# Hybrid decoder layer: x is transposed before its norm, the norm's two factors are applied later

**Profiler page.** How to read it: one execution, slowest core, us unless ns; L and a number is a source line. 1 busy time by engine, 2 the same in 40 slices (tenths; PEclk the granted TensorE clock), 3 DMA queues, 4 the chain that set the end, 5 groups by cost and what they waited for, 6 DMA issues and landing times.

```text
span 1112.9 us, 15704 instructions
## 1 busy us (share of the span) xinstructions
PE 1055.9 (95%) x5257; PEld 866.3 (78%) x5257; DVE 861.1 (77%) x1238; ACT 724.7 (65%) x956; POOL 135.9 (12%) x158
## 2 busy tenths in 40 slices
PE   3999999999888899999999999999999999999995
PEld 2888777777667688888888888888888888888872
DVE  5411266661998877768999999999999999999996
ACT  6312366652887622235887888888788888878863
POOL 1000000011000100002151211112121111212010
PEclk8999999999999899999999999999999999999998
DMA  7121111100040374466989999999999999999798
GB/s 244 54 76 39 38 38 38 38 1 1 2 154 1 100 266 152 152 241 272 395 349 409 406 390 380 390 377 386 386 379 387 378 387 382 393 383 376 287 387 313
DMA packets 58793, 273.32 MB, mean 246 GB/s; under 512 B 13088, under 2 KB 23488, under 8 KB 38272
## 3 DMA queue, kind: packets, MB, share of 16 engines
q1 hardware_dynamic: 49264, 255.20, 59.7%
q0 software_dynamic: 9344, 17.06, 4.1%
q10 hardware_dynamic: 144, 0.52, 0.1%
HBM read 255.97 MB, written 33.55 MB: 260 GB/s over the span
## 4 chain that ended last, share of the span: by engine, by line
PE 60%; DVE 4%; DMA 1%; ACT 1%; issue 0%; SPq 0%; DVEq 0%; POOLq 0%; ACTq 0%
PE ps_moe L69 18%; PE ps_moe L71 18%; PE ps_moe L73 18%; PE ps_moe L1495 2%; PE ps_moe L1540 1%; PE ps_moe L1278 1%; DVE w_lo L1460 1%; DVE qkvT L2002 1%; DVE wout_lo L1062 1%; PE ps_moe L1268 1%; DMA y_second<-y_d 0%; DMA y_d<-y_sb,entries 0%; PE ps_moe L1291 0%; PE ps_moe L1261 0%; PE ps_moe L1982 0%
## 5 line engine op out<-in xcount | busy, mean ns | idle before, releaser
L1460 DVE TENSOR_TENSOR w_lo<-qkvT,w_hi 128x1024 fp32r<-128x1024 f32 x192 | 223.9, 1225 | 3.0 <-ACT w_hi L1456 0.6
L1456 ACT ACTIVATE w_hi<-qkvT 128x1024 fp32r<-128x1024 f32 x192 | 192.5, 1057 | 13.3 <-PE ps_moe L73 13.3
L69 PE MATMUL ps_moe<-w_hi,x_hi 128*128 128x512 f32 x520 | 163.6, 396 | 1.2 <-DVE x_lo L1513 1.1
L71 PE MATMUL ps_moe<-w_lo,x_hi 128*128 128x512 f32 x520 | 160.9, 391 | 0.0
L73 PE MATMUL ps_moe<-w_hi,x_lo 128*128 128x512 f32 x520 | 160.4, 390 | 0.0
L1460 DVE TENSOR_TENSOR w_lo<-gate_up,w_hi 128x1024 fp32r<-128x1024 f32 x128 | 148.2, 1226 | 2.1 <-ACT w_hi L1456 0.4
L1456 ACT ACTIVATE w_hi<-gate_up 128x1024 fp32r<-128x1024 f32 x128 | 126.5, 1056 | 4.9 <-PE ps_moe L73 4.9
L73 PEld LDWEIGHTS ps_moe<-w_hi,x_lo 128*128 128x128 f32 x520 | 97.6, 188 | 21.1
L71 PEld LDWEIGHTS ps_moe<-w_lo,x_hi 128*128 128x128 f32 x520 | 97.6, 188 | 21.0
L69 PEld LDWEIGHTS ps_moe<-w_hi,x_hi 128*128 128x128 f32 x520 | 95.1, 188 | 19.5 <-DVE x_lo L1513 1.3
L69 PE MATMUL ps_proj<-hT_hi,k_parts 128*128 128x512 f32 x256 | 84.4, 401 | 1.6 <-DVE hT_lo L356 1.6
(11 more groups left out here) (269 smaller groups left out, 1838.2 us busy)
## 6 DMA issues: line engine op xcount, KB each, us to landing
qkvT<-in_w_exp_gate SPq DMA_DIRECT2D x32, 1024.0 KB, 8.6
qkvT<-in_w_exp_up SPq DMA_DIRECT2D x32, 1024.0 KB, 15.4
gate_up<-in_w_exp_gate SPq DMA_DIRECT2D x32, 1024.0 KB, 8.7
gate_up<-in_w_exp_up SPq DMA_DIRECT2D x32, 1024.0 KB, 15.4
qkvT<-in_w_exp_down SPq DMA_DIRECT2D x16, 2048.0 KB, 15.4
down<-in_w_exp_down SPq DMA_DIRECT2D x16, 2048.0 KB, 15.4
w_raw<-in_w_in SPq DMA_DIRECT2D x10, 1024.0 KB, 5.2
hn_d<-qkvT SPq DMA_DIRECT2D x16, 512.0 KB, 3.7
```

The lines of the kernel that those rows point to most:

```text
L69: nc_mm(o, lh, rh[h], start=start, stop=False)
L71: nc_mm(o, lh, rl[h], start=False, stop=False)
L1456: act.activation(two(w_hi, r), raw_unit(u, par), ACT.Copy).then_inc(q.split_high, 1)
L1460: dve.tensor_tensor(two(w_lo, r), raw_unit(u, par), two(w_hi, r).bitcast(F32), ALU.subtract).then_inc(q.split_low, 1)
```

**Timings so far.**

- median of 3 runs: 1114.28 us
- span of the profiled execution: 1112.9 us
- TensorE (PE) busy: 1055.9 us, 95%
- VectorE (DVE) busy: 861.1 us, 77%
- ScalarE (ACT) busy: 724.7 us, 65%
- GpSimd (POOL) busy: 135.9 us, 12%
- chain that ended last: PE 60%, DVE 4%, DMA 1%, ACT 1% of the span

**Reference program.**

```python
def rms_norm(x, w, eps=NORM_EPS):
    y = x * lax.rsqrt(jnp.mean(x * x, axis=-1, keepdims=True) + eps)
    return y * w

hn = rms_norm(x, mix_norm_w[l])          # x: (1, 1024, 1024) float32
proj = hn @ w_in[l]                      # w_in: 1024 x 2560, columns [q | k | v | lru_x | lru_gate]
q, k, v, xr, gr = jnp.split(proj, splits, axis=-1)
att = diff_attention(q, k, v, lam)       # 4 heads, causal, ALiBi; then a norm of each head
rnn = rglru_branch(xr, gr, ...)          # conv of 4 taps, two gates, a linear recurrence, times gelu(gr)
x = x + jnp.concatenate([att, rnn], axis=-1) @ w_out[l]
hn = rms_norm(x, ffn_norm_w[l])
x = x + hier_moe(hn, ...)                # 32 experts, top 1 of 4 groups, top 2 in it
return rms_norm(x, final_norm_w)
```

**Change tried.** x tiles are all asked for at once, each with a semaphore of its own; the first block of w_in (for column tiles 1 and 2) is asked for behind the first x tile. TensorE transposes raw x, four token tiles of one 128-row block k of D at a time (512 tokens), into four PSUM banks in turn. The norm weight is a scalar for each partition (`norm_col`) of the copy to `hT_hi` and of the subtraction to `hT_lo`. The squares are summed beside this; one Sqrt and one reciprocal give all tokens' factors, eight small VectorE operations put them on diagonals, eight matmuls with a matrix of ones spread them over the partitions, and ScalarE copies that out as `root_rows`. Each of the 16 column tiles is then taken out of PSUM by VectorE as a product with `root_rows`; for v, where tokens are partitions, ScalarE scales by `stat[:, 2]`.

```diff
--- before.py
+++ after.py
@@ -122,18 +122,21 @@
         rows = sb("rows", [32, P])
         chan = sb("chan", [P, 32])
         soft = sb("soft", [P, 8, CT])
-        stat = sb("stat", [P, 3, TT])
+        stat = persist["token_stat"]
         eps = sb("eps", [P, 1])
         ps = [ctx.enter_context(nc.psum_tensor(f"ps_proj{n}", [P, 2, HALF], F32)) for n in range(2)]
         ps_t = [ctx.enter_context(nc.psum_tensor(f"ps_turn{n}", [P, 2, HALF], F32)) for n in range(2)]
-        junk, xn_sb, norm_w = tmp[0:2], tmp[2:4], tmp[4]
-        x_sb = lambda n: qkvT[:, span(n, 1)].rearrange("p o n -> p (o n)")
+        norm_col = sb("norm_col", [P, KT])
+        junk, norm_rows = tmp[0:2], tmp[4][0:KT, 0:P]
+        ones, root_rows, root_diag = qkvT[:, 10, 0:P], qkvT[:, 11], qkvT[:, 9].rearrange("p (t n) -> p t n", n=P)
+        turn_banks = [ps_t[n][:, a] for n in range(2) for a in range(2)]
+        x_sb = lambda n: qkvT[:, n]
         conv_x, r_sb, i_sb, a_sb, t_sb = tmp
 
         rows_in = sem("rows_in")
-        norm_w_in = sem("norm_w_in")
+        norm_in = sem("norm_in")
         gates_in = sem("gates_in")
-        x_in = [sem(f"x_in{n}") for n in range(2)]
+        x_in = [sem(f"x_in{n}") for n in range(TT)]
         w_in = [sem(f"w_in{n}") for n in range(2)]
         consts = sem("consts")
         bias_own = sem("bias_own")
...
@@ -176,26 +183,21 @@
 
         @block.sync
         def _(sp):
-            for c in range(2):
-                sp.dma_start(x_sb(c), io["x"][0][c * P:(c + 1) * P, :]).then_inc(x_in[c], 16)
             def load(col, n, c):
 
                 sp.wait_ge(w_free, n)
                 sp.dma_start(w_raw[:, c], w_cols[:, :, bass.ds(col, 2 * P)]).then_inc(w_in[c], 16)
 
-            for i in range(1, TT // 2):
-                for c in range(2):
-
-                    sp.wait_ge(x_in[c], i * 16)
-                    sp.dma_start(x_sb(i * 2 + c), io["x"][0][bass.ds(i * (2 * P) + c * P, P), :]).then_inc(x_in[c], 16)
-                if i == 1:
+            for n in range(TT):
+                sp.dma_start(x_sb(n), io["x"][0][n * P:(n + 1) * P, :]).then_inc(x_in[n], 16)
+                if n == 0:
                     load(4 * HALF, 1, 0)
+            load(4 * HALF + 2 * P, 2, 1)
             for src, at, n in ((io["conv_w"], 0, 16), (io["conv_b"], 16, 4), (io["b_rgate"], 20, 4),
                                (io["b_igate"], 24, 4), (io["lru_lambda"], 28, 4)):
                 flat = src.rearrange("l w (t p) -> (l w t) p", p=P) if n == 16 else \
                     src.rearrange("l (t p) -> (l t) p", p=P)
                 sp.dma_start(rows[at:at + n, :], flat).then_inc(rows_in, 16)
-            load(4 * HALF + 2 * P, 2, 1)
             for n, name in enumerate(("lambda_q1", "lambda_k1", "lambda_q2", "lambda_k2")):
                 sp.dma_start(persist["lam_in"][:, n, :], io[name][0].partition_broadcast(P)).then_inc(persist["lam_loaded"], 16)
             for c in range(2):
...
@@ -239,22 +242,19 @@
         @block.scalar
         def _(act):
             link = Link(act, act_own)
-            act.dma_start(norm_w[:, :], io["mix_norm_w"][0].partition_broadcast(P)).then_inc(norm_w_in, 16)
-            act.wait_ge(ident0, 3)
+            act.dma_start(norm_rows, io["mix_norm_w"][0].rearrange("(k p) -> k p", p=P)).then_inc(norm_in, 16)
+            act.wait_ge(ident0, 4)
 
             link(act.activation(stat[:, 1, 0:1], eps[:, 0:1], ACT.Sqrt))
 
-            def square(i, c):
-                act.wait_ge(x_in[c], i * 16 + 16)
-                link(act.activation(junk[c][:, :], x_sb(i * 2 + c), ACT.Square,
-                                    accum_out=stat[:, 0, span(i * 2 + c, 1)]))
-                act.activation(stat[:, 1, span(i * 2 + c, 1)], stat[:, 0, span(i * 2 + c, 1)], ACT.Sqrt,
-                               bias=eps[:, 0:1], scale=1.0 / D).then_inc(root_ready, 1)
-
-            def high(i, c):
-                act.wait_ge(turned, i * 2 + (c + 3))
-                act.activation(hT_hi[:, :, span(i * 2 * P + c * P, P)],
-                               ps_t[c][:, :, :].rearrange("p a (k n) -> p (a k) n", n=P), ACT.Copy).then_inc(hi_out, 1)
+            def square(n):
+                act.wait_ge(x_in[n], 16)
+                link(act.activation(junk[n % 2][:, :], x_sb(n), ACT.Square, accum_out=stat[:, 0, n:n + 1]))
+
+            def high(half, k):
+                act.wait_ge(turned, half * KT + k + 1)
+                act.activation(hT_hi[:, k, half * HALF:(half + 1) * HALF], turn_banks[k % 4], ACT.Copy,
+                               scale=norm_col[:, k:k + 1]).then_inc(hi_out, 1)
 
             def split_high(n, c):
 
@@ -263,10 +263,6 @@
                 act.wait_ge(proj_done, n[0] + 1)
                 act.activation(w_hi[:, c % 2], w_raw[:, c // 2, :, (c % 2) * P:(c % 2 + 1) * P],
                                ACT.Copy).then_inc(w_hi_ready, 1)
-
-            def evacuate(n, dst, c):
-                act.wait_ge(proj_done, n + 3)
-                act.activation(dst, ps[c % 2][:, :, :].rearrange("p a n -> p (a n)"), ACT.Copy).then_inc(proj_out, 1)
 
             def gates(i, c):
 
@@ -284,20 +280,28 @@
                 act.activation(mixT[:, bass.ds(t, 1)], mixT[:, bass.ds(t, 1)], ACT.Gelu_apprx_tanh).then_inc(gelu_ready, 1)
 
 
-            square(0, 0)
-            square(0, 1)
-            for n in range(TT):
-                if n + 2 < TT:
-                    square((n + 2) // 2, n % 2)
-                high(n // 2, n % 2)
-                if n in (2, 4):
-                    split_high((n // 2 - 1, 16), n // 2 - 1)
+            square(0)
+            for c in range(2):
+                split_high((c, 16), c)
+            square(1)
+            square(2)
+            act.wait_ge(norm_ready, 1)
+            for half in range(2):
+                for k in range(KT):
+                    high(half, k)
+                if half == 0:
+                    for n in range(3, 6):
+                        square(n)
+            for n in range(6, TT):
+                square(n)
+            act.activation(stat[:, 1, :], stat[:, 0, :], ACT.Sqrt, bias=eps[:, 0:1], scale=1.0 / D).then_inc(root_ready, 1)
+            act.wait_ge(root_spread, 1)
+            act.activation(root_rows, ps_t[1][:, :, :].rearrange("p a n -> p (a n)"), ACT.Copy).then_inc(root_rows_ready, 1)
             act.wait_ge(chan_ready, 2)
             act.activation(soft[:, 2, :], soft[:, 1, :], ACT.Exp, scale=-1.0).then_inc(exp_ready, 1)
             for tile in range(8):
                 if tile:
                     split_high((tile + 1, 16 * ((tile + 1) // 4 + 1)), (tile + 1) % 4)
-                evacuate(tile, mixT[:, tile], tile % 4)
             for i in range(2):
                 for c in range(4):
                     tile = 8 + i * 4 + c
@@ -315,13 +319,13 @@
                         act.wait_ge(proj_out, 10)
                     if c % 2 == 1:
                         gates(i, c)
-                    evacuate(tile, qkvT[:, tile - 8], c)
             for j in range(TT):
                 act.wait_ge(proj_done, j + 19)
-                act.activation(v_nat[:, j], ps[j % 2][:, (j // 2) % 2], ACT.Copy).then_inc(proj_out, 1)
+                act.activation(v_nat[:, j], ps[j % 2][:, (j // 2) % 2], ACT.Copy, scale=stat[:, 2, j:j + 1]).then_inc(proj_out, 1)
                 if j == 0:
 
                     act.wait_ge(lru_done, CT + 1)
+                    act.wait_ge(proj_out, 16)
                     act.activation(q_parts[:, 0, 0], qkvT[:, 0], ACT.Copy).then_inc(hi_out, 1)
                     act.activation(k_parts[:, 0, 0], qkvT[:, 4], ACT.Copy).then_inc(hi_out, 1)
                     act.wait_ge(lam_sums, 2)
@@ -341,22 +345,16 @@
 
             dve.sem_inc(w_free, 2)
             dve.sem_inc(lru_done, 1)
-            def scale(i, c):
-                dve.wait_ge(root_ready, i * 2 + (c + 1))
-                link(dve.reciprocal(stat[:, 2, span(i * 2 + c, 1)], stat[:, 1, span(i * 2 + c, 1)]))
-
-                dve.wait_ge(turned, i * 2 + (c + 1))
-                dve.scalar_tensor_tensor(out=xn_sb[c][:, :], in0=x_sb(i * 2 + c),
-                                         scalar=stat[:, 2, span(i * 2 + c, 1)],
-                                         in1=norm_w[:, :], op0=ALU.mult, op1=ALU.mult).then_inc(xn_ready, 1)
-
-            def low(i, c):
-                dve.wait_ge(hi_out, i * 2 + (c + 1))
-                at = span(i * 2 * P + c * P, P)
-                dve.tensor_tensor(hT_lo[:, :, at], ps_t[c][:, :, :].rearrange("p a (k n) -> p (a k) n", n=P),
-                                  hT_hi[:, :, at].bitcast(F32), ALU.subtract).then_inc(lo_out, 1)
-
-            dve.wait_ge(norm_w_in, 16)
+            def low(half, k):
+                dve.wait_ge(hi_out, half * KT + k + 1)
+                at = slice(half * HALF, (half + 1) * HALF)
+                dve.scalar_tensor_tensor(out=hT_lo[:, k, at], in0=turn_banks[k % 4], scalar=norm_col[:, k:k + 1],
```

(102 more changed lines are left out.)

**Estimate beforehand.** TensorE is almost never idle from 26.59 to 268 us, so the change is worth its earlier start less new gaps: -3.7 us at the third tile + 3.4 at the scores = -0.3, 1113.9 us, range 1110.3 to 1117.3.

**Effect.** New time over old: 1.0068, so slower.

| | kernel before | changed kernel |
|---|---|---|
| timed, first comparison | 1114.39 us, median of 4 | 1123.6 us, median of 4 (1118.43 to 1124.92) |
| timed, second comparison | 1115.59 us, median of 17 | 1123.12 us, median of 6 (1121.7 to 1125.33) |
| span of the profiled execution | 1112.9 us | 1123.1 us |
| third column tile starts | 53.5 us | 52.75 us |
| products of v, first to last start | 219.6 to 267.4 us, 47.8 us | 219.4 to 273.0 us, 53.7 us |

The change makes the kernel slower: the ratio of the times is 1.0068 with an interval of 1.0048 to 1.0088, and 1.0068 (1.0052 to 1.0085) in the second comparison, some 7.6 us by these ratios (9.2 and 7.5 us by the medians). Forecast were 1113.9 us and a range that ended at 1117.3.

The account below looks back on a forecast made before the run.

Parts of the forecast that it names:

- The first product at 16.3 us: Start of the projection on TensorE: first product at about 16.3 us, full clock at 17, some 10 us earlier.
- The projection's third column tile at 50.0 us, 3.7 us gained: Projection: third column tile starts at about 50.0 us instead of 53.7, after spread, copy, soft chain, split and evacuation.
- 1.8 us on TensorE's wait for the diagonals: Before the third column tile: 1.8 us of wait for the last squares, the root and the diagonals.
- 1.8 us on the matmuls that spread them: Before the third column tile: the spreading matmuls on TensorE take 1.8 us.
- the copy, 1 us: Before the third column tile: the soft chain starts only after the spread and the 1 us copy of root_rows.
- A stall of 3.4 us at the first scores: End of projection: last evacuation delays the last recurrence, q and k splits come 3.6 us later, scores hold TensorE 3.4 us.
- a falling clock: Way to slower: new gaps drop the clock and the convolution comes late in each pair of tiles, 1118 us; slower 0.21.
- The convolution is then ready just as its tile ends: Projection: the other evacuations fit VectorE's gaps, so the convolution is ready as its tile ends; no loss in the sum.
- The tail was taken as given: Stages behind the first scores: the prediction's sum has no term for them.

**Why the prediction was wrong.**

The forecast was 1113.9 us, no change to speak of, as the sum of an early start (-3.7 us) and a stall of TensorE at attention's first scores (+3.4 us). The kernel got slower by 7.6 us. The main cause is on VectorE: it takes the projection's last column tile out of PSUM ahead of the last recurrence and so idles 8.7 us for a tile that is not finished, which holds TensorE for 3.2 us at the first scores. With this one evacuation put behind the recurrence the changed kernel got 5.9 us faster, to 1117.19 us; with VectorE's evacuations alone put into the kernel before, that kernel took 1122.2 us, a ratio of 1.0062. The second cause is a tensor of 96 bytes in each partition, with which GpSimd's last store takes 5.22 us instead of 1.65.
The stall was in the sum. What failed is the gain set against it, 3.7 us, of which 0.5 came, and two terms that the sum did not have: the low clock behind the stall, 0 to 2.6 us, and the stages behind the start of attention, which were put at nothing and cost 3.3 us.

**The first product at 16.3 us: right.** It was worked out from the rate at which x had landed, 280 GB/s, and three turns at the low clock, and measured at 16.57 us. That it takes the new order of the norm and not only the earlier requests for x is shown: the kernel before with all x tiles asked for at once had its first product at 24.8 us, inside the 24.8 to 26.6 us of six profiles with the old start, and the same time (ratio 0.9999).

**The projection's third column tile at 50.0 us, 3.7 us gained: too early by 2.8 us.** The prediction put 1.8 us on TensorE's wait for the diagonals with the tokens' factors (measured 1.9) and 1.8 us on the matmuls that spread them. These took 3.44 us, because the granted clock fell to 0.67 from 40 to 44 us, right behind that wait; without the wait they took 1.95 us. The term was sized at the wrong clock, though the wait that lowered it stood in the same sum. A second part, by the rows alone, is on the soft chain (VectorE's small operations on the recurrence's parameters), behind which the first evacuation stands: its wait for ScalarE's Exp grew from 0.27 to 1.74 us, since ScalarE's table load of 1.28 us now stood behind the copy of the spread factors. The prediction had counted the copy, 1 us, and not the load. With 1.6 us for the spread, 0.5 for this wait, 0.3 for the first product and 0.1 for the diagonals, 2.5 of the 2.8 us are accounted for. The tile came at 52.75 us; in the kernel before it came at 53.5, and not at the 53.7 us at which ScalarE took the tile before it out of PSUM, and which the prediction read. Even the 0.8 us that were left against the profile of the kernel before are mostly chance: with the old start it fell between 51.2 and 53.5 us in six profiles, median 52.6, with the new one and the factors handled as in the change between 52.0 and 52.75 us, median 52.2. That the start itself is worth some 7 us is shown: without any factors in the projection the third tile came at 45.4 us, and with the factors prepared earlier, and the soft chain behind the first evacuations, it came at 45.5 us and the time fell to 1114.73 us.

**A stall of 3.4 us at the first scores: right, 3.2 us.** What the step left out is the clock behind it. The prediction named a falling clock only as the way to the slower side, and had no price for it in the sum. In six profiles with this stall the clock was low afterwards in three, for 1.4 to 2.6 us; in the profile of the result the scores took 2.93 us instead of 1.66. With matmuls of no use in the stall it stayed at 1.00, as it did in three profiles without them, so that run does not settle it. The Trainium skill, TensorE: Matmul & The Clock Gate, section What's actually happening, says that the point of the switch is not tied to the kernel and so differs from run to run; the six profiles agree.

**"The convolution is then ready just as its tile ends": late by about 0.3 us, three times.** In the changed kernel TensorE idles 0.8 us in total ahead of the gates of the recurrent branch (L558), and the projection from the third tile to v is 166.6 us long instead of 166.1. With the convolution ahead of the evacuation it is 166.1 us again.

**The tail was taken as given: wrong by 3.3 us.** The prediction stopped at the start of attention, as if all behind it only shifted. The diff touches no instruction there, but it adds a persistent tensor of 96 bytes and so moves the addresses behind it. Putting 96 unused bytes into the kernel before brought a last store of 5.21 us and 1117.71 us (ratio 1.0016); keeping the three small vectors in another stage's tensor took the changed kernel back to 1.65 us and 1120.04 us. With the bytes in place and VectorE idle beside it, the store took 0.97 us.

The terms with their measured sizes: -0.5 us for the start (medians of the third tile), +0.5 for the convolution, +3.3 for the stall, 0 to 2.6 for the clock behind it, and +3.3 in the tail (medians), 6.6 to 9.2 us; the ratio gives 7.6. Not settled is why single executions differ by several us, and whether the addresses themselves or the shift of 0.03 us in the moment at which the two engines meet makes the store wait.

**What to carry to other kernels.**

A saving at the start is worth only what the next join lets through: follow the new start through every engine that takes part until the waits are those of before. An engine that works in order must not be given a wait for the newest result ahead of work that others need; put behind the recurrence, the same evacuation cost nothing in the v stage, 47.8 us as before. And a change that adds even a small persistent tensor can alter stages that it does not touch, so compare the tail too, and keep the addresses when one idea is to be measured.

**What the runs showed of the hardware.**

A GpSimd indirect store beside VectorE's operations with two SBUF inputs (scalar_tensor_tensor of 128x1024 fp32, 1.2 us each, back to back) took 1.65 us at the old addresses and after a shift of 32 bytes in each partition, 5.21 us after 96 bytes, and 2.82 us after 128 bytes, where VectorE had a gap; when held it ended 0.84 to 0.85 us after VectorE's end or the start of its gap, and it took 0.97 us with VectorE idle. The Trainium skill, SBUF — State Buffer, section Who interferes with whom, has VectorE and GpSimd share a port pair as an exclusive lock, and says of an operation with two SBUF inputs that it contends with GpSimd's reads; that descriptor generation is spared by it is marked there as inferred. The store also reads its indices, `entries`, from SBUF, so a wait of up to 4 us agrees with the first statement; whether the second fails here no run shows, and neither explains the 1.65 us.

TensorE's clock fell from 2.4 to 1.2 GHz behind an idle time of 1.9 us in all six profiles that have it (granted 0.57 to 0.73 from 40 to 44 us; the same matmuls without it ran at 1.00), and behind one of 3.2 us in three of six (0.57 from 235 to 240 us in the profile of the result). It stayed at 1.00 behind one of 1.9 to 2.6 us some 10 us later (52 to 56 us) in all of the first six, and behind the 3.2 us in the other three. An idle time of TensorE of 2 to 3 us may thus cost nothing more, or nearly as much again.
